# Gate-row products as routing's first work, and other shares of early expert products

### What does this kernel compute?

```python
mod = jnp.einsum('bd,de->be', jax.nn.silu(c), lw['w_ada']) + lw['b_ada']
sh1, sc1, g1, sh2, sc2, g2 = jnp.split(mod[:, None, :], 6, axis=-1)
...
ffn = peer_ffn(modulate(x, sh2, sc2), lw['peer_wq'], lw['peer_subkeys'], lw['peer_u'], lw['peer_v'])
x = post_ln(DN_ALPHA * x + g2 * ffn, lw['ln2_g'], lw['ln2_b'])

# in peer_ffn, 8 heads, 128 keys in each half, top 16
q = jnp.einsum('pd,de->pe', tb, wq).reshape(-1, PEER_HEADS, 2, half)
s = jnp.einsum('phik,hink->phin', q, subkeys).astype(jnp.float32)
s1, i1 = lax.top_k(s[:, :, 0], PEER_TOPK)
s2, i2 = lax.top_k(s[:, :, 1], PEER_TOPK)
cand = (s1[..., :, None] + s2[..., None, :]).reshape(s1.shape[0], PEER_HEADS, -1)
top_s, pos = lax.top_k(cand, PEER_TOPK)
...
act = jax.nn.gelu(jnp.einsum('pd,phkd->phk', tb, ue).astype(jnp.float32), approximate=False)
```

### What does the change do?

The gate-row products leave `norm_turned` and become TensorE's first work in `route_heads`, into two other banks of PSUM (6 and 7); their weights and `iota` are loaded in the normalisation, whose sync engine waits for them, and the stage that loaded `iota` is gone. VectorE adds the bias rows as its first work in routing. The 28 early tiles are shared out over the heads as 3, 3, 3, 3, 3, 3, 3, 7 in place of 3, 4, 3, 4, 3, 4, 3, 4.

```diff
-def row_products(pe, ps, cond, w, r, rows_done):
+def row_products(pe, ps, cond, w, r, rows_done, bank=0):
     for j in range(KD):
-        mm = pe.matmul(ps[:, r, :], cond[:, j, 0:1].to_broadcast([P, P]), w[:, r, 512 * j:512 * j + 512],
+        mm = pe.matmul(ps[:, bank + r, :], cond[:, j, 0:1].to_broadcast([P, P]), w[:, r, 512 * j:512 * j + 512],
                        start=(j == 0), stop=(j == KD - 1))
     mm.then_inc(rows_done, 1)
...
-                if b_row_load is not None:
-                    sp.dma_start(*b_row_load).then_inc(small_in, 16)
+                for dst, src in later:
+                    sp.dma_start(dst, src).then_inc(small_in, 16)
+                if later:
+                    sp.wait_ge(small_in, 16 * len(later))
...
+ROUTE_SHARES = (3, 3, 3, 3, 3, 3, 3, 7)
...
-def route_heads(core, k, x, iota16, chosenT, h_dram):
+def route_heads(core, k, x, iota16, chosenT, h_dram, row_job):
...
-            share = ROUTE_TILES * (h + 1) // H - ROUTE_TILES * h // H
+            share = ROUTE_SHARES[h]
...
+                for r in range(2):
+                    row_products(pe, ps, cond, w_row, r, rows_done, 6)
                 tiles(2)
...
                 link = chain(dve, dsteps)
                 big = [P, NXC, TOPK, TOPK]
+                for r in range(2):
+                    dve.wait_ge(rows_done, r + 1)
+                    dve.tensor_tensor(rows[:, r, :], ps[:, 6 + r, :], b_rows[:, r, :], ALU.add)
...
-        with ExitStack() as ctx:
-            sb = lambda n, s: ctx.enter_context(core.sbuf(n, s))
-            w, b_rows = sb("mod_w3", [P, 2, KD * 512]), sb("b_rows3", [P, 2, 512])
-            norm_turned(core, k, [([xs[:, t, :] for t in range(NXC)], 0, 0)], True, cols[:, 3 * KD:4 * KD, :],
-                        cols[:, 2 * KD:3 * KD, :], (xh, xl), k.conds[:, 1], w, rows[:, 2:4, :], b_rows,
-                        [d["w_ada_rows"][2 + r] for r in range(2)],
-                        None, (b_rows[:], d["b_ada_rows"][2:4].partition_broadcast(P)))
         with ExitStack() as ctx:
             iota, chosenT = (ctx.enter_context(core.sbuf(n, s)) for n, s in (("iota", [P, P]), ("chosenT", [P, 3, NX])))
-            load_all(core, [(iota[:], d["iota"].partition_broadcast(P))])
-            route_heads(core, k, (xh, xl), iota[:, 0:TOPK], chosenT, h_dram)
+            with core.sbuf("mod_w4", [P, 2, KD * 512]) as w, core.sbuf("b_rows3", [P, 2, 512]) as b_rows:
+                loads = [(w[:, r, :], d["w_ada_rows"][2 + r]) for r in range(2)]
+                loads += [(b_rows[:], d["b_ada_rows"][2:4].partition_broadcast(P)), (iota[:], d["iota"].partition_broadcast(P))]
+                norm_turned(core, k, [([xs[:, t, :] for t in range(NXC)], 0, 0)], True, cols[:, 3 * KD:4 * KD, :],
+                            cols[:, 2 * KD:3 * KD, :], (xh, xl), k.conds[:, 1], w, rows[:, 2:4, :], b_rows, later=loads)
+                route_heads(core, k, (xh, xl), iota[:, 0:TOPK], chosenT, h_dram, (k.conds[:, 1], w, rows[:, 2:4, :], b_rows))
             spread_gates(core, k, (xh, xl), chosenT, iota[:], g_dram, h_dram)
```

More of the change, by code:

```diff
@@ L116, in modulated_products, with norm_turned @@
     return turned
-def row_products(pe, ps, cond, w, r, rows_done):
+def row_products(pe, ps, cond, w, r, rows_done, bank=0):
     for j in range(KD):
-        mm = pe.matmul(ps[:, r, :], cond[:, j, 0:1].to_broadcast([P, P]), w[:, r, 512 * j:512 * j + 512],
+        mm = pe.matmul(ps[:, bank + r, :], cond[:, j, 0:1].to_broadcast([P, P]), w[:, r, 512 * j:512 * j + 512],
                        start=(j == 0), stop=(j == KD - 1))
     mm.then_inc(rows_done, 1)
-def norm_turned(core, k, groups, centre, scale, shift, hT, cond, w, rows, b_rows, w_rows=None, opening=None, b_row_load=None):
+def norm_turned(core, k, groups, centre, scale, shift, hT, cond, w, rows, b_rows, w_rows=None, opening=None, later=()):
     nc, ps = core.nc, k.ps
@@ L215, in _ @@
                     dve.wait_ge(cols_ready, 1)
-                elif w_rows is None:
+                elif w_rows is None and not later:
                     dve.wait_ge(xn_ready, NT)
@@ L237, in _ @@
                                       ALU.subtract).then_inc(low_done, 1)
-                if b_row_load is not None:
-                    dve.wait_ge(small_in, 16)
                 if w_rows is not None:
@@ L318, in _ @@
                             else:
-                                if t == 0 and j < 2 and opening is None and w_rows is None:
+                                if t == 0 and j < 2 and opening is None and w_rows is None and not later:
                                     pe.wait_ge(rows_read, j + 1)
@@ L2196, in route_heads @@
                         "score_done", "score_read", "head_done", "shift_ready", "exp_ready", "chosen_ready", "turned", "turn_read",
-                        "dsteps") as (
+                        "rows_done", "dsteps") as (
                 block, w_in, keys_in, high_ready, low_ready, tile_done, tile_read, h_ready, h_stored,
-                score_done, score_read, head_done, shift_ready, exp_ready, chosen_ready, turned, turn_read, dsteps):
+                score_done, score_read, head_done, shift_ready, exp_ready, chosen_ready, turned, turn_read, rows_done, dsteps):
+            cond, w_row, rows, b_rows = row_job
             @block.sync
```

### What did one profiled run look like?

How to read it: one execution, slowest core, us unless ns; L and a number is a source line. 1 busy time by engine, 2 the same in 40 slices (tenths; PEclk the granted TensorE clock), 3 DMA queues, 4 the chain that set the end, 5 groups by cost and what they waited for, 6 DMA issues and landing times. The chain is left out here.

```text
span 4326.1 us, 50701 instructions
## 1 busy us (share of the span) xinstructions
PE 3846.8 (89%) x19207; PEld 3086.9 (71%) x19207; DVE 2475.1 (57%) x4067; ACT 1520.6 (35%) x2291; POOL 871.0 (20%) x445
## 2 busy tenths in 40 slices
PE   7979989979998588888799979979799999999995
PEld 4768966448887577677555438867688788888884
DVE  2647860137778377777600139999755454545454
ACT  3334321035555245554511033346422222223231
POOL 0210002003333011111111014412144221212120
PEclk9979999989999799999899989989899999999997
DMA  4111003321110111111042223335655332434331
GB/s 183 40 40 40 20 20 112 127 78 44 45 49 25 50 36 49 41 43 46 14 160 92 112 98 113 118 102 196 223 198 195 117 136 103 139 102 141 102 137 43
DMA packets 135460, 403.33 MB, mean 93 GB/s; under 512 B 16368, under 2 KB 55136, under 8 KB 125664
## 3 DMA queue, kind: packets, MB, share of 16 engines
q1 hardware_dynamic: 135264, 400.68, 26.9%
HBM read 348.18 MB, written 52.45 MB: 93 GB/s over the span
## 5 line engine op out<-in xcount | busy, mean ns | idle before, releaser
L2684 POOL TENSOR_TENSOR ex_vl<-ex_v,ex_vh 128x1024 fp32r<-128x1024 f32 x80 | 191.8, 2398 | 684.8 <-ACT ex_vh L2672 684.8
L2668 ACT ACTIVATE ex_ab<-ps 128x512 f32<-128x512 f32 x80 | 47.9, 599 | 610.6 <-PE ps L346 610.6
L344 PE MATMUL ps<-ex_xh,ex_ul 128*128 128x512 f32 x640 | 250.5, 391 | 8.2 <-DVE ex_ul L2691 8.2
L344 PE MATMUL ps<-hT_high,ma_wl 128*128 128x384 f32 (+1 forms) x576 | 232.7, 404 | 25.0 <-DVE ma_wl L3638 25.0
L2710 DVE TENSOR_TENSOR ex_acc<-ex_acc,ps 128x512 f32<-128x512 f32 x160 | 109.8, 688 | 248.0 <-PE ps L346 248.0
L1848 DVE TENSOR_TENSOR mg_sg<-mg_sg,ps 128x512 f32<-128x512 f32 x32 | 22.0, 687 | 399.5 <-PE ps L1797 365.0
L345 PE MATMUL ps<-ex_xl,ex_uh 128*128 128x512 f32 x640 | 250.2, 391 | 0.0
L346 PE MATMUL ps<-ex_xh,ex_uh 128*128 128x512 f32 x640 | 250.1, 391 | 0.0
L344 PE MATMUL ps<-ex_vh,ex_al 128*128 128x512 f32 x640 | 249.1, 389 | 0.0
L346 PE MATMUL ps<-ex_vh,ex_ah 128*128 128x512 f32 x640 | 249.1, 389 | 0.0
L345 PE MATMUL ps<-ex_vl,ex_ah 128*128 128x512 f32 x640 | 249.1, 389 | 0.0
(11 more groups left out here) (537 smaller groups left out, 10375.1 us busy)
## 6 DMA issues: line engine op xcount, KB each, us to landing
ex_u<-in_peer_u SPq DMA_DIRECT2D x80, 512.0 KB, 4.2
ex_v<-in_peer_v SPq DMA_DIRECT2D x80, 512.0 KB, 4.6
gates_by_expert<-sg_gbuf SPq DMA_DIRECT2D x8, 4096.0 KB, 15.1
ma_w<-in_w_in_ma SPq DMA_DIRECT2D x48, 512.0 KB, 3.5
ev_v<-in_peer_v SPq DMA_DIRECT2D x48, 512.0 KB, 3.6
hg_w<-in_w_in_hg SPq DMA_DIRECT2D x40, 512.0 KB, 3.5
ex_g<-gates_by_expert SPq DMA_DIRECT2D x20, 1024.0 KB, 4.8
mg_wg<-in_w_merge SPq DMA_DIRECT2D x16, 1024.0 KB, 5.0
```

The lines of the kernel that those rows point to most:

```text
L344: pe.matmul(out, a[1], b[0], start=start, stop=False)
L2668: act.activation(ab[:, j % 2, :], ps[:, j % 2, :], ACT.Gelu).then_inc(h_read, 1)
L2684: pool.tensor_tensor(vl[:, j], v[:, j % 2], vh[:, j].bitcast(F32), ALU.subtract).then_inc(vl_ready, 1)
```

### What were the times without the change?

| | us |
|---|---|
| median of 3 runs | 4326.95 (4325.41 to 4329.9) |
| the profiled execution's own time | 4327.85 |
| span of its trace | 4326.1 |
| TensorE busy (whole span) | 3846.8 (89%) |
| VectorE busy | 2475.1 (57%) |
| ScalarE busy | 1520.6 (35%) |
| GpSimd busy | 871.0 (20%) |

### What did the forecast say?

VectorE's search was taken to bound this stretch, idling 34.6 us for the first scores, then running eight heads back to back. A 0.4 us earlier start plus 2.0 us of slow start saved gave 2.4 us: 4324.5 us, range 4318.5 to 4329.5.

### Did it help?

New time over old: 0.997, so close to no change.

| | before | after |
|---|---|---|
| median | 4328.56 us (10 runs, 4325.41 to 4332.69) | 4315.68 us (10 runs, 4311.65 to 4319.5) |
| profiled execution, its span | 4327.85, 4326.1 us | 4319.5, 4317.7 us |

The change makes the kernel 12.9 us faster: the ratio is 0.997, with a 95% interval of 0.996 to 0.9979.

What follows compares the result with a forecast made beforehand.

Steps and rivals of the forecast that it cites:

- The earlier start: Normalisation into routing: routing begins 0.4 us earlier and 2.0 us of half-clock start is saved, 2.4 us in sum.
- The new shares "are worth nothing by themselves": Early tiles in routing: no gain, since no head after the first waited for scores and TensorE's work keeps its length.
- The way to slower: Routing's search: new tile order shifts which VectorE operations GpSimd's splits stretch; multiplies at 2.4 us, about 4337 us; slower: 0.04.
- a gain of over 0.2%: Whole kernel: the outcome of faster by over 0.2%, given a chance of 0.08.

### Why was the prediction wrong?

It forecast 4324.5 us, some 2.4 us faster; the kernel became 12.9 us faster, to 4315.68.

**The earlier start: right.** It let the normalisation end without the gate-row products, put a 2.2 us boundary between the stages behind it, expected the products to run their first microseconds at half clock after some 12 us of idle TensorE, and gained 2.4 us. The trace has a boundary of 2.2 us, a granted clock of 0.53 in the products' first 4 us after 11.93 us of idleness, products of 15.85 us, and a search that starts 2.7 us sooner. With the old shares and the rest of the change the median was 3.5 us lower, 4325.43 against 4328.96 us, with an interval that reaches up to no change; the trace carries this step better than the times do.

**The new shares "are worth nothing by themselves": this step failed.** The shares say how many of the 28 early tiles TensorE multiplies beside each of the eight heads of VectorE's search. The prediction reasoned that no head after the first waits for scores and that TensorE's work within routing keeps its length. Both hold: the evictions of routing's 44 tiles span 248.3 us before and after. But the search's own length was taken as fixed, and it depends on which GpSimd instructions run beside it. The new shares alone, put into the kernel before, took 4317.6 us, 11.4 us faster: that is the main cause of the outcome. Seven heads of search took 220.7 us before, with four of them near 29 to 31 us and three of 34.1; with the new shares they took 204.7, with six heads of 29.0.

**The engine behind it.** VectorE's cast and its two-input operations and GpSimd's weight splits (the subtraction that makes the low part of each weight tile) get in each other's way; in a 34.1 us head the cast shows 2.34 us instead of 0.23, and two multiplies 3.30 instead of 1.22, which is the 6.3 us above the 27.8 us of the last, undisturbed head. When the splits were cut to an eighth of their columns in the kernel before (which leaves out part of the computation), with its old shares and with TensorE's order kept, the heads fell to 28.0 us and the kernel took 4316.91 us. With full splits the search keeps step with the tiles instead: TensorE finishes one every 5.44 us, the splits follow at that pace, and the six heads between the first and the last took 29.0 us each with the new shares, just as far apart as their scores came. The new shares move three tiles behind the search's path, 16.3 us at that pace, and the seven heads took 16.0 us less.

**The way to slower was the right mechanism with the wrong sign.** The prediction named the splits that stretch VectorE's operations, and let a new order hit more of them; it hit fewer. Of its 4337 us only 6.4 us came from a row (sixteen multiplies at 2.4 instead of 2.00 us); for the growth of the other operations it named none. The hint lay in the average: 2.00 us over sixteen multiplies was ten of 1.22 or 1.23 us and six of 3.30, and the six stood in the long heads. So a gain of over 0.2% was held unlikely (0.08), for want of a look at the heads one by one.

**What held the gain down.** The search shrank by 16.0 us, of which 5.1 were lost again: the last head's exponential follows ScalarE's eviction of the last early tile, and VectorE waits 5.10 us for it. Now TensorE's tiles set the end of routing, and no longer the search.

**What stays open.** That the splits make the long heads was shown by cutting them; that the search falls into step with the tiles is read from the traces, and no experiment forced it. In 24 heads (the second to seventh of before, of after, and of the changed kernel with the shares 3, 4, 3, 4, 3, 4, 3, 4 and 4, 4, 4, 3, 3, 3, 3, 4) those whose cast met a split begun 0.13 us or so ahead of it took 33.8 to 34.1 us, and those whose cast came first 29.0 to 29.7. Whether that tenth of a microsecond picks a head's length or only goes with it was not tested. Three fours ahead of the last share cost the same in those two orders (seven heads in 220.7 and 221.1 us, with 38 splits begun in them in both), which fits the pace of the tiles; why the long heads of the second order are the second, fourth and sixth is not shown.

### What carries over to other kernels?

An engine that never waits by the profile can still be slowed by its neighbour: compare each instruction's shortest and longest time, and the loop's turns one by one, before its length is taken as fixed. A loop whose turns come out as long as the turns of another engine, with no wait between the two, is a sign of such a coupling. Here, with GpSimd beside a bound VectorE, the number of GpSimd instructions inside the bound stretch counted (38 splits begun in the first seven heads before, 35 after), and moving three of them behind it paid though no dependency was shortened. Then look for the next thing that ends last: here an exponential queued behind the evictions took back 5.1 of 16.0 us.

### What did the runs show of the hardware?

The waiting is booked as busy time on both sides: the split shows 3.48 us instead of 2.40 when it comes second, the multiply 3.30 instead of 1.22. Not every operation is touched: the reduction kept 1.22 us, and the eight MAX8 on `pr_sc` kept 1.65 us while a split of 2.40 us ran beside them.

The two engines settled into a fixed rhythm. With full splits the second to seventh heads took 29.0 to 29.7 us or about 34, and nothing in between; with the new shares the same offset between cast and split, 0.15 us, came back six times to a hundredth of a microsecond.
